# Feed-forward groups of 8, 8 and 6 chunk pairs, the last two products of an even group exchanged, and one plain pair fewer

## The chip, the cores and the metric

The kernel runs on one core of a Trainium2 chip. A core has TensorE (PE, matrix products; PEld is its weight load), VectorE (DVE), ScalarE (ACT), GpSimd (POOL) and SyncE (SP), which here only issues transfers. Engines have their own instruction queues and wait for each other through semaphores. SBUF is the on-chip memory, PSUM the small memory that TensorE writes to. The metric is the device time of one execution in microseconds; lower is better.

## The reference

One inference step of a two-layer network, on 128 context tokens and 512 latent tokens (640 in all) of width 1024. A layer normalises and modulates its input, projects it once, feeds four mixers (two attentions with local windows, a Fourier mixer, a differential attention), merges them with sigmoid gates, and ends in a SwiGLU feed-forward block of inner width 2816. What the change touches is this:

```python
p = h @ w_in                                   # 1024 -> 2304, columns for the four mixers
...
x = x + g1 * (jnp.sum(gates * up, axis=2) @ w_o)
h2 = rmsnorm(x, norm2_g) * (1.0 + sc2) + sh2
a, b = jnp.split(h2 @ w_ffn_in, 2, axis=-1)    # 2816 columns each
x = x + g2 * ((jax.nn.silu(a) * b) @ w_ffn_out)
```

Inputs and outputs are float32. All weights change from layer to layer; `DEPTH` is 2.

## The kernel before

Activations lie with channels on the 128 partitions: `x`, `H` (the normalised, modulated input) and so on have 8 rows of chunks of 128 channels and 640 tokens. Each large product is done in split float32: an operand is copied to a high part (ACT, type fp32r) and a low part (DVE: the difference), and three matmuls, high by high, high by low and low by high, stand for one. A matmul has 320 tokens as its moving width, `TH`, half of the 640.

**Plain chunks.** `chunk` multiplies one 128-column chunk of weights with all 8 rows of `H`: 8 x 3 x 2 halves = 48 matmuls. A pair of chunks (for SwiGLU the chunk of `a` and the chunk of `b` that belongs to it) takes 96. In blocks, a pair is a 2 x 2 block matrix times a 2 x 2 block matrix, eight block products.

**Fast pairs.** `fast_product` does a pair by a Strassen-Winograd scheme with seven block products P1 to P7 of 12 matmuls each, 84 in all. For it, DVE forms sums of the raw weight blocks (`weight_sums`, 4 of a pair, 512 wide), ACT and DVE split each of the seven operands (`fast_hi`, `fast_lo`) into a ring of `RING` = 6 places in `wr`, and once in a layer and stage the activations get four "turned" blocks: ACT forms `H`'s unsplit rows (`raw_rows`, 16 instructions), DVE subtracts blocks (`turned_sums`, 4 of 1280 elements), ACT and DVE split the four results (`turned_hi`, `turned_lo`). The results are the quarters C11, C12, C21, C22 of the pair. C11 = P1 + P2; U2 = P1 + P6 accumulates in the bank of P1; P5 comes on top (C22 = P7's copy + that), and P3 on top of that (C12); P7 and then P4 share another bank (C21 = the copy of U2 + P4's bank). Each step is read out by ACT or DVE before TensorE may add the next: P6 waits for `p1_out`, P5 for `u2_out`, P3 for `c22_out`, P4 for `p7_out`.

**Order of the products.** `ring_order` writes it out: P1 of pair 0, then for each pair P2, P6, P7, P5, P1 of the next pair, P3, P4. The first bank (`bank`) alternates with the parity of the pair between `lp[0]` and `lp[1]`; P2 is in `lp[0]`'s second half, P7 and P4 in `lp[1]`'s. `ring_places` gives the place in the ring of each operand: its number modulo 6, the last one moved to place 3 if that gives 0.

**Stages of a layer.** W_IN (3 plain pairs, then 6 fast pairs: group `FAST_IN`), the Fourier mixer and 40 attention steps with the gate and branch products filled in between, W_O, then the feed-forward block. It has 22 pairs in three groups A, B and C of 8, 7 and 7. Group A begins with 3 plain pairs (`first_pair` and `chunk`), and then 5 fast pairs. The hidden rows of a group go to `G`; after each group follow its output chunks OUT_A, OUT_B, OUT_C (`outward`): 8 chunks, each with one unit of 6 matmuls per pair of the group, alternating between `lp[0]` and `lp[1]`.

**What sets the order around the change.** The five instruction streams are written out by hand; nothing is scheduled by a planner. ACT and DVE each run `plain_hidden` once per plain pair of the feed-forward block, then per group the first operands, `fast_step` for each product, and `hidden_hi` and `hidden_lo` for the last hidden row. The first output weights are split by `out_first_hi` on ACT (it waits until the ring places under them have been used for the last time) and `weight_lo` on DVE (in the step of the second-last product). SP issues loads in program order: `raw_pair` loads the two raw chunks of a pair, the fourth raw buffer `wx` only once the turned blocks no longer need the room under it (`t_lo`). In layer 0 the modulation rows of layer 1 are computed in small matmuls (`modulate_half`, line 1033) behind P4 of some pairs of groups A and B, the last one behind the last P4.

## Time and profile before

| | |
|---|---|
| device time, median of 3 runs | 2202.97 us (2202.61 to 2203.21) |
| the profiled execution | 2201.25 us |
| its span, first to last instruction | 2199.5 us |
| mean granted TensorE clock | 0.996 |
| PE busy | 2137.2 us, 97% of the span, 15247 matmuls |
| DVE busy | 1309.4 us, 60% |
| ACT busy | 900.8 us, 41% |
| DMA queue 1 | 223.50 MB, 30.5% of 16 engines |

TensorE is busy nearly always, but matmuls are pipelined, and a short wait between two of them shows only as a bracket behind a row of the timeline: `[idle before <-releaser]`. The stretch from one row's start to the next row's start, against the number of matmuls in it, is a better measure than the busy time. "issue" as a releaser means that the profile shows nothing that was waited for.

### The profile page before, as it was taken

The page shows a single profiled execution, that of the slowest core. Times are in us where ns is not written, and L with a number is a line of the kernel's source. Part 1 is how long each engine was busy: PE and PEld are TensorE (multiplying, and loading weights), DVE is VectorE, ACT ScalarE, POOL GpSimd, SP SyncE. Part 2 cuts the span into 40 slices and gives each one's busy share as a digit, 9 for nine tenths or more (in the row PEclk, how much of TensorE's full clock was granted, in tenths as well). Part 3 has the DMA queues.
Part 4 walks back from the last instruction along what each step waited for, and adds up shares of the span by engine and source line. Part 5 has one row for each costly group of instructions (what it writes and reads, how often), then busy time and mean ns, then how long its engine had stood idle before and what let it go on. Part 6 is the DMA issues. An engine that isn't in the chain of part 4 may idle for free. (4 is left out here: it accounts for less than half of the span.)

```text
span 2199.5 us, 38208 instructions
## 1 busy us (share of the span) xinstructions
PE 2137.2 (97%) x15247; PEld 2012.3 (91%) x15247; DVE 1309.4 (60%) x2493; ACT 900.8 (41%) x1574; POOL 0.2 (0%) x4
## 2 busy tenths in 40 slices
PE   8999999999999999999999999999999999999997
PEld 7998887888998999999989988888899899999997
DVE  5665656665447737558466575566644575484764
ACT  4533443443326415425344344444433363252441
POOL 0000000000000000000000000000000000000000
PEclk9999999999999999999999999999999999999998
DMA  7633321112241422322454233111124132222222
GB/s 294 226 139 105 122 77 49 49 49 67 95 157 63 151 90 90 128 91 77 148 180 171 86 129 120 46 49 49 49 97 155 61 97 68 87 77 77 87 73 82
DMA packets 70774, 225.81 MB, mean 103 GB/s; under 512 B 6992, under 2 KB 13776, under 8 KB 70480
## 3 DMA queue, kind: packets, MB, share of 16 engines
q1 hardware_dynamic: 70608, 223.50, 30.5%
q8 instruction: 116, 1.90, 0.4%
q14 instruction: 50, 0.41, 0.1%
HBM read 215.48 MB, written 6.55 MB: 101 GB/s over the span
## 5 line engine op out<-in xcount | busy, mean ns | idle before, releaser
L755 PE MATMUL lp<-H,wr 128*128 128x320 f32 x4800 | 764.9, 313 | 14.2 <-DVE H L1611 8.0
L755 PEld LDWEIGHTS lp<-H,wr 128*128 128x128 f32 x4800 | 707.4, 188 | 41.5 <-issue 27.2
L1022 PE MATMUL lp<-H,wr 128*128 128x320 f32 x2256 | 350.7, 310 | 5.4 <-DVE tmp L1901 4.0
L1022 PEld LDWEIGHTS lp<-H,wr 128*128 128x128 f32 x2256 | 334.2, 188 | 12.2 <-issue 11.4
L755 PE MATMUL lp<-G,wr 128*128 128x320 f32 x2112 | 311.2, 309 | 3.2 <-issue 3.2
L755 PEld LDWEIGHTS lp<-G,wr 128*128 128x128 f32 x2112 | 309.8, 187 | 5.0 <-issue 5.0
L1239 ACT ACTIVATE wr<-wst 128x1280 fp32r<-128x1280 f32 (+2 forms) x136 | 153.5, 1129 | 179.1 <-PE lp L755 178.5
L1633 DVE TENSOR_TENSOR wr<-wst,wr 128x1280 fp32r<-128x1280 f32 (+2 forms) x152 | 198.3, 1305 | 40.9 <-ACT wr L1239 35.4
L1022 PE MATMUL lp<-TT,wr 128*128 128x320 f32 x1368 | 213.1, 308 | 2.1 <-issue 2.1
L1325 ACT ACTIVATE wr<-wst 128x512 fp32r<-128x512 f32 x256 | 159.6, 627 | 127.5 <-PE lp L1022 75.4
L1022 PEld LDWEIGHTS lp<-TT,wr 128*128 128x128 f32 x1368 | 203.7, 188 | 2.5 <-issue 2.5
L1653 DVE SCALAR_TENSOR_TENSOR x<-lp,mod,x 128x128 f32 (+3 forms) x192 | 72.6, 433 | 195.4 <-PE lp L755 195.4
L1872 DVE TENSOR_TENSOR wr<-wst,wr 128x512 fp32r<-128x512 f32 x256 | 173.4, 684 | 9.1 <-ACT wr L1325 8.9
L755 PE MATMUL lp<-BR,wr 128*128 128x320 f32 x960 | 161.1, 313 | 1.8 <-DVE tmp L1690 1.8
L755 PEld LDWEIGHTS lp<-BR,wr 128*128 128x128 f32 x960 | 143.3, 188 | 7.3 <-issue 3.0
L1281 ACT ACTIVATE prob<-ss,st 128x640 f32<-128x640 f32 (+1 forms) x88 | 59.8, 679 | 132.3 <-DVE st L1732 130.9
L1281 ACT ACTIVATE prob<-sp,st 128x640 f32<-128x640 f32 (+3 forms) x72 | 51.4, 714 | 130.0 <-DVE st L1728 119.1
L1260 ACT ACTIVATE tmp<-lp,vc 128x640 f32<-128x640 f32 x64 | 50.7, 792 | 120.9 <-PE lp L755 120.9
L1293 ACT ACTIVATE pts<-ss 128x640 f32<-128x640 f32 (+3 forms) x120 | 64.3, 571 | 64.5 <-PE ss L923 43.0
L1731 DVE TENSOR_REDUCE st<-ss 128x1 f32<-128x640 f32 (+1 forms) x88 | 59.4, 674 | 50.4 <-PE ss L896 37.8
L1528 ACT ACTIVATE tmp<-x 128x640 f32 (+1 forms) x32 | 23.6, 739 | 153.8 <-DVE x L1653 153.8
L1690 DVE SCALAR_TENSOR_TENSOR tmp<-tmp,lp 128x640 f32<-128x640 f32 x48 | 39.2, 816 | 69.6 <-PE lp L755 69.4
(202 smaller groups left out, 2121.5 us busy)
## 6 DMA issues: line engine op xcount, KB each, us to landing
wst<-wgu SPq DMA_DIRECT2D x64, 640.0 KB, 3.9
wst<-wff SPq DMA_DIRECT2D x72, 512.0 KB, 3.7
sm<-adb SPq DMA_DIRECT2D x13, 2048.0 KB, 8.3
wst<-win SPq DMA_DIRECT2D x30, 512.0 KB, 4.2
wst<-wfb SPq DMA_DIRECT2D x32, 448.0 KB, 3.3
bt<-bias SPq DMA_DIRECT2D x32, 320.0 KB, 3.4
adae<-adb SPq DMA_DIRECT2D x8, 1024.0 KB, 15.2
wst<-wo SPq DMA_DIRECT2D x16, 512.0 KB, 3.7
```

The source lines that it names most:

```text
L755: mm = pe.matmul(out[:, h, 0:TH], w[wi], act[:, ai, k, h * TH:(h + 1) * TH], start=first and i == 0, stop=last and i == 2)
L1022: mm = pe.matmul(bank(m, which), operand(g, i, wi)[:, k * P:(k + 1) * P], passing(g, which, ai, k), start=fresh and k == 0 and j == 0, sto ...
L1239: act.activation(wr[:, s, 0, 0:w], wst[:, s, 0:w], ACT.Copy).then_inc(w_hi[s], 1)
L1260: act.activation(halves(tmp[:, 2 + n % 2, :]), lp[0][:, :, 0:TH], ACT.Tanh, bias=vc[:, i:i + 1], scale=0.5).then_inc(drained[0], 1)
L1281: act.activation(prob[:, u, lo:hi], src, ACT.Exp, bias=nm[:, q:q + 1], scale=SC_DIFF if kind == "df" else 1.0, accum_out=rs[:, q:q + 1]).t ...
L1293: act.activation(pts[:, f % 2, lo:KEYS], sflat[u][:, lo:KEYS], ACT.Copy).then_inc(pt_out, 1)
L1325: act.activation(operand(g, i, 0), source(m, which), ACT.Copy).then_inc(op_hi, 1)
L1633: ve.tensor_tensor(wr[:, s, 1, 0:w], wst[:, s, 0:w], wr[:, s, 0, 0:w].bitcast(F32), ALU.subtract).then_inc(w_lo[s], 1)
L1653: m = ve.scalar_tensor_tensor(out=x[:, k, a:b], in0=lp[s][:, h, a - h * TH:b - h * TH], scalar=mod[:, gate + 2 * j + s, c:c + 1], in1=x[:, ...
L1690: ve.scalar_tensor_tensor(out=halves(mg[:, kd, :] if first else tmp[:, 1, :]), in0=gate, scalar=1.0, in1=up, op0=ALU.add, op1=ALU.mult).th ...
L1731: own.step(ve.tensor_reduce(mx, S[:, at_:at_ + KEYS - lo], AX.X, ALU.max))
L1872: ve.tensor_tensor(operand(g, i, 1), source(m, which), operand(g, i, 0).bitcast(F32), ALU.subtract).then_inc(op_lo, 1)
```

## The change

Five edits that belong together:

1. The feed-forward groups have 8, 8 and 6 pairs instead of 8, 7, 7, and group A has 2 plain pairs (`PLAIN_FF`) and 6 fast pairs instead of 3 and 5. W_IN keeps 3 plain and 6 fast pairs. So all four groups of fast pairs (6, 6, 8, 6) are even; before they were 6, 5, 7, 7.
2. In `ring_order` the last pair of an even group does P4 before P3. `ring_places` is as it was.
3. The one wait in front of the first output chunk for C11, C12 and C21 becomes two: `first_bank_free` before its use of `lp[0]`, which for an even group needs C12 only of the second-last pair, and `second_bank_free` before `lp[1]`. SP may load the first output weights one pair earlier.
4. ACT copies the first P1 of a group out (`first_product_out`) behind the fourth operand instead of behind the sixth.
5. The work on the turned blocks in the feed-forward block moves behind the second plain pair, and its order becomes 2, 3, 1, 4; `wx` is then loaded after the fourth turned block instead of the third.

```diff
-FA, FB, FC = 8, 7, 7
-PLAIN = 3
+FA, FB, FC = 8, 8, 6
+PLAIN, PLAIN_FF = 3, 2
...
-        order += [(m, P3), (m, P4)]
+        order += [(m, P3), (m, P4)] if m + 1 < pairs or pairs % 2 else [(m, P4), (m, P3)]
...
                         if r == 3 and g <= FAST_A:
-                            sy.wait_ge(t_lo, turned_set(l, g) + 3)
+                            sy.wait_ge(t_lo, turned_set(l, g) + (4 if g == FAST_A else 3))
...
+            def first_bank_free(l, g):
+
+                other = FAST[g] % 2 == 0
+                pe.wait_ge(c11_out, pairs_before(l, g, FAST[g]))
+                pe.wait_ge(c12_out, pairs_before(l, g, FAST[g] - other))
...
+            def first_product_out(l, g, m):
+
+                n = pairs_before(l, g, m)
+                act.wait_ge(prod, OPS * pairs_before(l, g, 0) + PLACE[g][m, P1] + 1)
...
+                act.activation(tmp[:, 1, 0:TH], bank(m, P1), ACT.Copy).then_inc(p1_out, 1)
...
                 def plain_hidden(i, s):
                     weight_lo(behind(l, FF_A, i, 0))
-                    if i == PLAIN - 1:
+                    if i == PLAIN_FF - 1:
                         fast_lo(l, FAST_A, 0)
                         weight_sums(l, FAST_A, 0, (2,))
                         fast_lo(l, FAST_A, 1)
                         fast_lo(l, FAST_A, 2)
+                        turned_lo(l, FAST_A, 1, 2)
...
-                plain_hidden(0, 0)
+                plain_hidden(0, 1)
+                weight_sums(l, FAST_A, 0, (1, 3))
                 turned_sums(l, FAST_A)
-                plain_hidden(1, 1)
-                for nth, which in enumerate((2, 3, 4)):
-                    turned_lo(l, FAST_A, nth + 1, which)
-                weight_sums(l, FAST_A, 0, (1, 3))
-                plain_hidden(2, 0)
-                turned_lo(l, FAST_A, 4, 1)
+                plain_hidden(1, 0)
...
                     fast_lo(l, g, 3)
+                    if g == FAST_A:
+                        turned_lo(l, g, 2, 3)
+                        turned_lo(l, g, 3, 1)
                     weight_sums(l, g, 0, (4,))
                     fast_lo(l, g, 4)
+                    if g == FAST_A:
+                        turned_lo(l, g, 4, 4)
```

The first place is DVE's queue where group A begins, in layer 0. Before, from the product of the last plain pair (line 2112) to C22 of the first fast pair (line 1901); `s1t<-wx` is the first weight sum of the second fast pair:

```order
L2112 TENSOR_TENSOR tmp<-lp,tmp 128x640 [waits drained0,lin1]
L2117 TENSOR_TENSOR G<-tmp,G 128x640 [waits a_hi,drained1]
L1951 TENSOR_TENSOR H<-mg,H 128x4x320 [waits t_hi]
L1872 TENSOR_TENSOR wr<-wst,wr 128x512 [waits op_hi]
L1866 TENSOR_TENSOR wst<-wst 128x512 [waits op_lo,w_sum]
L1872 TENSOR_TENSOR wr<-s1t,wr 128x512 [waits op_hi]
L1872 TENSOR_TENSOR wr<-wst,wr 128x512 [waits op_hi]
L1897 TENSOR_TENSOR tmp<-tmp,lp 128x320 [waits prod,p1_out,hid]
L1872 TENSOR_TENSOR wr<-wst,wr 128x512 [waits op_hi]
L1855 TENSOR_TENSOR s1t<-wx 128x512 [waits op_lo,ld_q3,ld_q2]
```

The same stretch of the change:

```order
L2137 TENSOR_TENSOR tmp<-lp,tmp 128x640 [waits drained0,lin1]
L2142 TENSOR_TENSOR G<-tmp,G 128x640 [waits a_hi,drained1]
L1896 TENSOR_TENSOR wr<-wst,wr 128x512 [waits op_hi]
L1975 TENSOR_TENSOR TT<-mg,TT 128x1280 [waits t_hi]
L1975 TENSOR_TENSOR H<-mg,H 128x4x320 [waits t_hi]
L1890 TENSOR_TENSOR wst<-wst 128x512 [waits op_lo,w_sum]
L1896 TENSOR_TENSOR wr<-s1t,wr 128x512 [waits op_hi]
L1975 TENSOR_TENSOR TT<-mg,TT 128x1280 [waits t_hi]
L1896 TENSOR_TENSOR wr<-wst,wr 128x512 [waits op_hi]
L1921 TENSOR_TENSOR tmp<-tmp,lp 128x320 [waits prod,p1_out,hid]
L1896 TENSOR_TENSOR wr<-wst,wr 128x512 [waits op_hi]
L1879 TENSOR_TENSOR s1t<-wx 128x512 [waits op_lo,ld_q3,ld_q2]
```

Three splits of turned blocks now stand between the product of the last plain pair and C11, where one stood; a fourth stands directly ahead of line 2137. Two of the three are of `TT`, which were done a plain pair earlier.

The second place is TensorE at the end of group C in layer 0: the products of the last pair behind its P2, and the first output chunk. Before (P6 and P7, P5 and P3 in one row, P4):

```order
L1022 MATMUL lp0<-TT_56,wr_89 128x320 x12
L1022 MATMUL lp1<-TT_56,wr_89 128x320 x12
L1022 MATMUL lp0<-H_52,wr_89 128x320 x24
L1022 MATMUL lp1<-TT_56,wr_89 128x320 x12
L755 MATMUL lp0<-G_55,wr_89 128x320 x42
```

And in the change (P6 and P7 in one row, P5, P4, P3):

```order
L1036 MATMUL lp1<-TT_56,wr_89 128x320 x24
L1036 MATMUL lp1<-H_52,wr_89 128x320 x12
L1036 MATMUL lp1<-TT_56,wr_89 128x320 x12
L1036 MATMUL lp1<-H_52,wr_89 128x320 x12
L756 MATMUL lp0<-G_55,wr_89 128x320 x36
```

P4 has moved between P5 and P3, and nothing of the last pair but P2 is in `lp0` any more.

The third place is ACT at the end of group B in layer 0. Before, with 7 pairs, from the copy of P7 on:

```order
L1351 ACTIVATE tmp_87<-lp1 128x320 [waits hid,prod]
L1325 ACTIVATE wr_89<-wst_88 128x512 [waits ld_q1,prod]
L1377 ACTIVATE wr_89<-wst_88 128x896 [waits prod,ld_w0]
L1357 ACTIVATE tmp_87<-lp0 128x320 [waits hid,prod]
L1382 ACTIVATE G_55<-tmp_87 128x640 [waits hid,prod]
```

And in the change, with 8 pairs:

```order
L1370 ACTIVATE tmp_87<-lp1 128x320 [waits hid,prod]
L1396 ACTIVATE wr_89<-wst_88 128x1024 [waits prod,ld_w0]
L1376 ACTIVATE tmp_87<-lp1 128x320 [waits hid,prod]
L1401 ACTIVATE G_55<-tmp_87 128x640 [waits hid]
```

The copy of the first output weights (line 1377, then 1396) has kept its place in the queue. The value of `prod` that it waits for does not show here: it is the last use of ring places 0 to 2. For 7 pairs that is product 45 of 49, for 6 pairs product 39 of 42, and for 8 pairs product 56 of 56.

## Rows read from the trace of the kernel before

**Rows 1.** Who waited for whom on PE: us in total, times, longest us.

```profile
PE lp L1022 <- DVE tmp L1901: 4.0, 6, 0.7
PE lp L755 <- issue: 3.2, 4, 0.8
...
PE lp L1022 <- DVE qk L1901: 1.3, 2, 0.7
```

**Rows 2.** Timeline of PE, end of group C, layer 0: start us, us, engine line.

```profile
1005.91 5.44 PE L1022 MATMUL lp<-H,wr 128*128 128x320 f32 x36
...
1018.23 5.44 PE L1022 MATMUL lp<-H,wr 128*128 128x320 f32 x36
...
1055.19 1.92 PE L1022 MATMUL lp<-H,wr 128*128 128x320 f32 x12
1057.79 2.00 PE L1022 MATMUL lp<-H,wr 128*128 128x320 f32 x12 [0.67 <-DVE tmp L1901]
1059.62 1.92 PE L1022 MATMUL lp<-TT,wr 128*128 128x320 f32 x12
1062.35 37.93 PE L755 MATMUL lp<-G,wr 128*128 128x320 f32 x257 [0.80 <-issue]
```

**Rows 3.** Timeline of PE, start of OUT_A, layer 0.

```profile
775.88 24.31 PE L755 MATMUL lp<-G,wr 128*128 128x320 f32 x164
```

**Rows 4.** Timeline of ACT, end of the W_IN group, layer 0: the copy of C12's kind.

```profile
165.73 0.44 ACT L1351 ACTIVATE qk<-lp 128x320 f32<-128x320 f32 x1 [1.27 <-PE lp L1022]
```

**Rows 5.** Timeline of DVE: splits of weights of two widths.

```profile
676.88 1.23 DVE L1633 TENSOR_TENSOR wr<-wst,wr 128x1024 fp32r<-128x1024 f32 x1 [2.32 <-ACT wr L1239]
...
1058.16 1.08 DVE L1633 TENSOR_TENSOR wr<-wst,wr 128x896 fp32r<-128x896 f32 x1
```

**Rows 6.** Timeline of ACT, feed-forward block of layer 0.

```profile
675.73 1.05 ACT L1239 ACTIVATE wr<-wst 128x1024 fp32r<-128x1024 f32 x1
...
694.20 3.58 ACT L1397 ACTIVATE TT<-mg 128x1280 fp32r<-128x1280 f32 x3
...
700.58 1.14 ACT L1325 ACTIVATE wr<-wst 128x512 fp32r<-128x512 f32 x2
```

**Rows 7.** Timeline of PE, plain pairs 2 and 3 and group A's start, layer 0.

```profile
678.16 28.82 PE L755 MATMUL lp<-H,wr 128*128 128x320 f32 x192 [0.43 <-DVE wr L1633]
...
706.96 3.77 PE L1022 MATMUL lp<-H,wr 128*128 128x320 f32 x24
711.76 3.76 PE L1022 MATMUL lp<-TT,wr 128*128 128x320 f32 x24 [1.03 <-issue]
```

**Rows 8.** Timeline of DVE, the same stretch of layer 0.

```profile
686.90 4.54 DVE L1946 TENSOR_TENSOR mg<-mg 128x1280 f32<-128x1280 f32 x3 [2.13 <-ACT mg L1389]
...
695.58 4.29 DVE L1951 TENSOR_TENSOR TT<-mg,TT 128x1280 fp32r<-128x1280 f32 x3
...
701.24 0.69 DVE L1872 TENSOR_TENSOR wr<-wst,wr 128x512 fp32r<-128x512 f32 x1
...
703.48 0.69 DVE L1872 TENSOR_TENSOR wr<-wst,wr 128x512 fp32r<-128x512 f32 x1 [0.16 <-ACT wr L1325]
707.02 0.82 DVE L2112 TENSOR_TENSOR tmp<-lp,tmp 128x640 f32<-128x640 f32 x1 [2.85 <-PE lp L755]
708.73 0.82 DVE L2117 TENSOR_TENSOR G<-tmp,G 128x640 fp32r<-128x640 f32 x1 [0.88 <-ACT G L1550]
...
714.63 0.68 DVE L1855 TENSOR_TENSOR s1t<-wx 128x512 f32<-128x512 f32 x1
...
717.77 0.48 DVE L1901 TENSOR_TENSOR tmp<-tmp,lp 128x320 f32<-128x320 f32 x1
```

**Rows 9.** The load of wx: landing of the first in layer 0; all feed-forward ones' median.

```profile
DMA to landing us min/median/max: 3.4/3.4/3.4
...
wx<-wff SPq DMA_DIRECT2D x16, 512.0 KB, 4.9
```

**Rows 10.** Stretches of PE: us, busy (x), granted clock, DMA share, GB/s.

```profile
1115.00:1118.40 3.40, 3.40 (x27) 0.50 0.76 235
```

More of the change, by code:

```diff
@@ L702, in _ @@
                 outward_weights(W_O, wo, 3)
-                for j in range(PLAIN):
+                for j in range(PLAIN_FF):
                     for s in range(2):
@@ L715, in _ @@
                     src = (wfa, wfb[:, :, :, 0:FB * P], wfb[:, :, :, FB * P:(FB + FC) * P])[g - FAST_A]
-                    for s in range(2):
-                        sy.wait_ge(op_lo, nth_op(l, g, FAST[g] - 1, (P3, P4)[s]))
+                    last = FAST[g] - 1
+                    for s, freed in enumerate(((last - 1, P4), (last, P3)) if last % 2 else ((last, P3), (last, P4))):
+                        sy.wait_ge(op_lo, nth_op(l, g, *freed))
                         weight(l, out, src, 0, s)
@@ L808, in fill @@
                     else:
+                        if (n, k) == (0, KD):
+                            second_bank_free(l, FAST_IN)
                         if k == KD:
@@ L1113, in _ @@
                         turn_of(c0, turn_at(l, c0))()
-                    if which == P4:
+                    if which == (P3 if m == FAST[FAST_IN] - 1 else P4):
                         turn_chunk(c0)
@@ L1132, in _ @@
                     mm.then_inc(f1, 1)
-                for out_of in (c11_out, c12_out, c21_out):
-                    pe.wait_ge(out_of, pairs_before(l, FAST_IN, FAST[FAST_IN]))
+                first_bank_free(l, FAST_IN)
                 fill(l, 0, "f")
@@ L1183, in _ @@
                 first_pair(l, FF_A, S_H2)
-                for j in range(1, PLAIN):
+                for j in range(1, PLAIN_FF):
                     for s in range(2):
@@ L1202, in outward @@
                         for s in range(2):
+                            if isinstance(j, int) and j == 0:
+                                (second_bank_free if s else first_bank_free)(l, g)
                             weights(l, out, j, s)
                             chunk(l, out, j, s, G_by_half, range(UNITS[out]), ready=None if s else ready)
-                    pe.wait_ge(c11_out, pairs_before(l, g, FAST[g]))
-                    pe.wait_ge(c12_out, pairs_before(l, g, FAST[g]))
-                    pe.wait_ge(c21_out, pairs_before(l, g, FAST[g]))
                     outward(0, inner)
@@ L1325, in fast_hi @@
                 act.activation(operand(g, i, 0), source(m, which), ACT.Copy).then_inc(op_hi, 1)
+            def first_product_out(l, g, m):
+                n = pairs_before(l, g, m)
+                act.wait_ge(prod, OPS * pairs_before(l, g, 0) + PLACE[g][m, P1] + 1)
+                if n:
+                    act.wait_ge(c11_out, n)
+                if g == FAST_A and m == 0:
+                    act.wait_ge(split, l * PER_SPL + SP0[S_GA] + PLAIN_FF - 1)
+                act.activation(tmp[:, 1, 0:TH], bank(m, P1), ACT.Copy).then_inc(p1_out, 1)
             def fast_step(l, g, i):
@@ L1334, in fast_step @@
                 if which == P1:
-                    if n:
-                        act.wait_ge(c11_out, n)
-                    if g == FAST_A and m == 0:
-                        act.wait_ge(split, l * PER_SPL + SP0[S_GA] + 2)
-                    act.activation(t1[:, 0:TH], A, ACT.Copy).then_inc(p1_out, 1)
+                    if m:
+                        first_product_out(l, g, m)
                 if which == P6:
@@ L1462, in _ @@
                             fast_hi(l, FAST_IN, o)
-                for o in range(RING // 2, RING):
+                fast_hi(l, FAST_IN, RING // 2)
+                first_product_out(l, FAST_IN, 0)
+                for o in range(RING // 2 + 1, RING):
                     fast_hi(l, FAST_IN, o)
@@ L1545, in plain_hidden @@
                     weight_hi(behind(l, FF_A, i, 1))
-                    if i == PLAIN - 1:
+                    if i == PLAIN_FF - 1:
                         for o in range(RING // 2):
                             fast_hi(l, FAST_A, o)
+                        turned_hi(l, FAST_A, 2)
+                        turned_hi(l, FAST_A, 3)
                     act.wait_ge(drained[1], 1 + l * PER_DR + D0[FF_A] + i + 1)
                     act.activation(G[:, i, 0, :], tmp[:, s, :], ACT.Copy).then_inc(a_hi, 1)
-                plain_hidden(0, 0)
+                plain_hidden(0, 1)
                 raw_rows(l, FAST_A, 24)
-                plain_hidden(1, 1)
-                for which in (2, 3, 4):
-                    turned_hi(l, FAST_A, which)
-                plain_hidden(2, 0)
-                act.wait_ge(lin[1], 1 + l * PER_DR + D0[FF_A] + PLAIN)
+                plain_hidden(1, 0)
+                act.wait_ge(lin[1], 1 + l * PER_DR + D0[FF_A] + PLAIN_FF)
                 turned_hi(l, FAST_A, 1)
@@ L1564, in _ @@
                             fast_hi(l, g, o)
-                    for o in range(RING // 2, RING):
+                    fast_hi(l, g, RING // 2)
+                    first_product_out(l, g, 0)
+                    if g == FAST_A:
+                        turned_hi(l, g, 4)
+                    for o in range(RING // 2 + 1, RING):
                         fast_hi(l, g, o)
```

25 lines of the change are left out of this document (14 added, 11 removed).

## The prediction

> **What bounds the kernel now.** TensorE does: it is busy 97% of the span. So I read first who TensorE waits for [rows 1], then its timeline around the ends and the start of a group, and only then DVE, ACT and the loads at the same times. The six waits on line 1901 plus two [rows 1] are one at the end of each of the eight fast groups; the four "issue" waits of line 755 stand before output chunks. Where no bracket stands, TensorE runs at its own pace: 84 matmuls, one fast pair, take 1018.23 - 1005.91 = 12.32 us, so a matmul takes 0.1467 us and a block product 1.76 [rows 2].
>
> **Stalls at a group's end.** P5 starts at 1055.19, P3 only at 1057.79: 2.60 us, of which 1.76 are work. With 0.07 more in the first matmuls after the wait (P3 to P4 is 1.83) the stall is 0.91 [rows 2]. It is made of a DVE read-out of 0.48 (as in rows 8, line 1901) and 0.42 of handing on. P4 to the first output matmul is 2.73 us: stall 0.97, with the restart 1.04 [rows 2]. The four "issue" waits say where that second one occurs: C in layer 0 and A, B, C in layer 1. In layer 0, A and B have modulation matmuls there, and OUT_A starts with no wait at all [rows 3].
>
> In the change P4 stands behind P5, and P3 finds C22 read out long ago. The 0.91 goes in all eight groups. What comes late next:
>
> - W_IN, twice. The transposes behind the last product now need C12 at once. ACT's copy of 0.44 [rows 4] and 0.42 of handing on: 0.86 comes back. Gain 0.1 each. **-0.2.**
> - C, twice. The first output weights are split by ACT while P4 runs and by DVE behind C21. P4's last result is there 0.16 after P3 starts; C21 0.4, a split of 768 columns 0.95 (from 0.16 less per 128 columns, rows 5), handing on 0.15: 1.7 of P3's 1.76. No stall. 2 x (0.91 + 1.04) = **-3.9.**
> - A. 1024 columns take 1.23 [rows 5], so 2.0 against 1.76: a stall of 0.3. Layer 1: -1.95 + 0.3. Layer 0: its modulation matmuls, now between P4 and P3, hide that; only 0.91 goes. **-2.6.**
> - B, with 8 pairs. The operands of its last two products lie in ring places 0 and 1, so ACT may copy the output weights only after the last product. 1.05 for 1024 columns [rows 6], 1.23 on DVE [rows 5], 0.42 + 0.05 of handing on: 2.75 us with TensorE idle. In both layers, since the modulation matmuls now end before P3. 5.5 against 0.91 + 1.95 before: **+2.6.**
>
> In all groups the last hidden row is ready about 3.2 us behind P3 (silu 0.44, product, copy and difference of 0.8 each as in rows 8, handing on), and it is wanted 5 units x 0.88 = 4.4 us behind the start of the chunk at the earliest. Output chunks of C get shorter, 5.28 us for 6.16; nothing in the trace waits for their weights. I count both as nothing.
>
> **One plain pair fewer.** Pairs 2 and 3 take 28.7 us for their 192 matmuls (28.82 less the 0.16 that the last one drains, rows 7), waits for weights included; one is 14.3, and a fast pair is 12.32. 2 x 2.0 = **-4.0.** This is all that the arithmetic gives.
>
> **The head of group A.** This is where the sum is decided. Layer 0, all times as in the trace of before. The second plain pair starts at 678.16 as now, so P1 starts at 692.4 and P6 could at 692.4 + 3.52 = 695.9. Before, the turned blocks had 14 us more. Step by step:
>
> 1. The four subtractions end at 691.4, the last three after a wait of 2.13 us for ACT's raw rows [rows 8], which start no earlier now. Two weight sums now stand before them, and their load (now issued behind the split at 680.1) delays them a little: 691.6.
> 2. First three operands and a sum: from 701.24 to 704.17 now [rows 8], so 694.5. Turned block 2: ACT 1.2 [rows 6], DVE 1.43 [rows 8]: 696.5. Then the product of the last plain pair.
> 3. From that product (707.02) to P6 (711.76) it is 4.74 now [rows 7, 8]. Two operand copies leave this stretch on ACT, 0.52 each [rows 6]: 3.7. **P6 at 700.2, 4.3 us late.**
> 4. DVE splits operand 4 at 699.8, then turned 3, turned 1, a sum, operand 5, turned 4: 0.6 + 1.4 + 1.4 + 0.6 + 0.6 + 1.5, end at 705.9. P5 waits for U2, which stands in ACT's queue behind the silu of C11, and C11 behind all this on DVE: about 707.9. P6 and P7 would be done at 703.7, so another 4.2 us.
> 5. `wx` is only now loaded. Issue at about 706.05, landing 3.4 (this very load, alone) to 4.9 (median) later [rows 9]; I take 3.8, near the first, since only one more load runs beside it: 709.85. DVE's queue stands at `s1t<-wx` from 707.5.
> 6. From `s1t<-wx` (714.63) to the end of C22 (717.77 + 0.48) it is 3.6 now [rows 8]: 713.5. **P3 at 713.65.** Without stalls it would be at 692.4 + 6 x 1.76 = 702.95.
>
> So the head costs 10.7 us of idle TensorE against 1.3 now (711.76 - 706.96 = 4.80, less 3.52, rows 7): +9.4, rounded down to 9.3 for C22 of the first pair, which was near its limit too. Two layers: **+18.6.** Behind P3 DVE has 3.5 us to catch up and does.
>
> **Bounds.** With the load in 3.4 the head costs 9.0, with 5.3 (two loads sharing the engines) 10.8. If DVE's queue alone ruled, it would be 7.0. The B end costs 2.3 to 3.1, by a weight split of 896 columns [rows 5] or one more handing on.
>
> **Sum.** -0.2 - 3.9 - 2.6 + 2.6 - 4.0 + 18.6 = +10.5 us. The span would be 2210.0 and that execution 2211.8; the median of the runs is 1.7 above the profiled execution, so I say **2213.5 us**, for bounds of the terms 2209 to 2217.
>
> **Rivals.**
>
> *The head is covered (faster).* If the turned blocks are ready as P6 and P5 come, that is, if the head costs no more than the 1.3 it does now, the sum is -8.1: 2194.9. For it: DVE idles 2.1 us in front of the subtractions and 2.9 in front of line 2112 [rows 8]. Against: these idle times lie before ACT's raw rows and behind the turned splits, and between 691.6 and C22 DVE has some 17 us of work for TensorE's 10.6. The change wins if the head costs less than 8.1 / 2 = 4.05 more per layer than now. 13%.
>
> *DVE's queue rules, not the load.* If `wx` lands before DVE asks, P3 is 2.3 earlier in each layer: 2208.9. 10%.
>
> *B does not stall.* If the ring places do not bind, 2 x 2.75 less: 2208. 4%.
>
> *The clock falls.* TensorE runs at full clock in nearly the whole span, but once, behind mostly narrow matmuls, the granted clock was 0.50 (1.2 GHz) for 3.4 us [rows 10]. The two idle stretches of over 4 us in each head are longer than any wait that this trace has behind its first matmul. A fall behind P6 or P5 would be free: P3 waits for the load anyway, with 2.3 us in hand. One behind P3 would lose half of 3.4: +1.7 per layer, 2216.9. 8%. The Trainium skill ("TensorE: Matmul & The Clock Gate", section "Why this matters for your kernels") says that an idle gap of some length between bursts of matmuls puts the engine back to half clock. No such gap within a dense stretch is in this trace; if the rule holds here the falls come, but behind the gap, so mostly where they are free.
>
> *Halfway.* ACT and DVE dovetail better than I laid them out and the head costs 3 to 5 more than now: 2201 to 2205, no change or nearly. 5%.
>
> My own case has 60%, from 2209 to 2217.
>
> **Chances and range.** About 0.2%, 4.4 us, is what a measurement of this kernel can tell from no change. Faster 0.13 (the first rival); within it 0.05; slower 0.82 (own case, load, B, clock). The range takes in the load and ring rivals and a slow load with a clock fall: 2203 to 2221.
>
> **What would show it.** In the new timeline of TensorE: idle before P6 of group A of about 4 us in both layers (step 3), of 4 before P5 (step 4), with U2's copy ending just before, and 2 before P3, released by line 1925; on DVE, a wait for a load of `wx` in front of `s1t<-wx` (step 5); 2.7 before the first output chunk of B, and none before C's; no wait between P5 and the next product at any group's end; and at the end of W_IN a wait of 0.8 before the transposes. I am wrong if P6 of group A starts within 2 us of P2's end, or if `s1t<-wx` finds its load landed; the first turns the sign, the second takes 4.6 us off.

## The result, and the profile after

| | before | after |
|---|---|---|
| median of the runs, us | 2203.09 (4 runs, 2202.61 to 2204.62) | 2216.03 (4 runs, 2213.70 to 2218.91) |
| ratio, 95% interval | | 1.0057 (1.0045 to 1.0069) |
| profiled execution, us | 2201.25 | 2215.45 |
| its span, us | 2199.5 | 2213.7 |
| its mean granted clock | 0.996 | 0.990 |

The change makes the kernel slower, by 12.6 us by the ratio (9.9 to 15.2). The forecast was 2213.5: it added 10.5 to the profiled execution and 1.7 more for the median. Between the two profiled executions the difference is 14.2.

**The head of group A.** TensorE's timeline, first layer 0, then layer 1 (start us, us, engine line; [idle before it <- who ended it]):

```profile
692.53 3.77 PE L1036 MATMUL lp<-H,wr 128*128 128x320 f32 x24
700.16 6.20 PE L1036 MATMUL lp<-TT,wr 128*128 128x320 f32 x24 [3.87 <-ACT tmp L1347]
707.80 3.76 PE L1036 MATMUL lp<-H,wr 128*128 128x320 f32 x24 [1.43 <-DVE wr L1896]
713.23 2.00 PE L1036 MATMUL lp<-H,wr 128*128 128x320 f32 x12 [1.67 <-DVE tmp L1925]
...
1788.90 6.26 PE L1036 MATMUL lp<-TT,wr 128*128 128x320 f32 x24 [3.98 <-ACT tmp L1347]
1796.55 3.75 PE L1036 MATMUL lp<-H,wr 128*128 128x320 f32 x24 [1.38 <-DVE wr L1896]
1802.23 1.99 PE L1036 MATMUL lp<-H,wr 128*128 128x320 f32 x12 [1.93 <-DVE tmp L1925]
```

In [rows 7] the first pair's P6 waits once, and then everything runs. Now there are three waits: before P6 (700.16), P5 (707.80) and P3 (713.23). From P1 to P3 it is 20.70 us in layer 0, and 21.09 in layer 1 (from 1781.14), for six products, which take 10.56: 10.1 and 10.5 us are lost. Of these, 2.4 are no wait: P6 and P7 take 6.2 us instead of 3.76; their clock is below.

The same stretch on DVE, which answers to [rows 8]:

```profile
700.38 1.48 DVE L1975 TENSOR_TENSOR TT<-mg,TT 128x1280 fp32r<-128x1280 f32 x1
701.78 1.48 DVE L1975 TENSOR_TENSOR H<-mg,H 128x1280 fp32r<-128x1280 f32 x1
...
704.39 1.48 DVE L1975 TENSOR_TENSOR TT<-mg,TT 128x1280 fp32r<-128x1280 f32 x1
...
706.40 0.48 DVE L1921 TENSOR_TENSOR tmp<-tmp,lp 128x320 f32<-128x320 f32 x1
...
709.46 0.69 DVE L1879 TENSOR_TENSOR s1t<-wx 128x512 f32<-128x512 f32 x1 [1.98 <-issue]
```

The three turned splits (the low parts of turned blocks 3, 1 and 4) of 1.48 us each stand between the last plain row's work and C11 (706.40), one behind another. Then DVE waits for `wx`. SyncE's queue shows why: the load leaves only when the last turned block is split, and lands 3.4 us later.

```profile
705.95 0.33 SPq L577 DMA_DIRECT2D wx<-wff  x1
```

**P1 in layer 1.** In front of the head's first product there is a new wait too, in this layer alone. Elsewhere, before and after, P1 starts 0.13 or 0.14 us behind the start of the small matmuls ahead of it, here 0.98:

```profile
1780.16 0.38 PE L852 MATMUL ss<-con,grow 128*128 128x128 f32 x2
1781.14 3.78 PE L1036 MATMUL lp<-H,wr 128*128 128x320 f32 x24 [0.60 <-DVE wr L1896]
```

DVE splits that operand late because its queue stood 4.52 us (3.54 in layer 0) in front of the first of the two weight sums that now stand ahead of the turned sums, waiting for its load.

**The end of group B.** The first output matmul in layers 0 and 1, with 2.80 us from the end of the last product (2.64 of them in the bracket):

```profile
944.99 5.24 PE L756 MATMUL lp<-G,wr 128*128 128x320 f32 x25 [2.64 <-issue]
...
2023.81 6.39 PE L756 MATMUL lp<-G,wr 128*128 128x320 f32 x23 [2.64 <-issue]
```

At the end of C nothing waits any more ([rows 2] had 0.67 and 0.80 there):

```profile
1075.10 1.92 PE L1036 MATMUL lp<-H,wr 128*128 128x320 f32 x12
1076.94 8.31 PE L756 MATMUL lp<-G,wr 128*128 128x320 f32 x55
```

**The clock.** Stretches of TensorE: us, busy (x), granted clock, DMA share, GB/s.

```profile
698.80:705.60 6.80, 5.44 (x20) 0.50 0.00 0
944.60:947.90 3.30, 2.91 (x11) 0.50 0.51 158
2023.20:2029.90 6.70, 6.09 (x23) 0.50 0.46 137
1128.90:1132.20 3.30, 3.23 (x12) 0.50 1.01 416
1285.90:1289.20 3.30, 3.18 (x13) 0.50 0.00 0
1787.70:1794.40 6.70, 5.50 (x21) 0.50 0.00 0
```

TensorE runs at 1.2 GHz (a granted clock of 0.50) behind the waits of both heads and of both ends of B, behind a wait of 2.61 us where layer 1 begins, and once in layer 1's attention, behind one of 1.57. Before had [rows 10] where layer 1 begins, and one stretch more, from 22.8 to 26.2 us, that the prediction, which says "once", overlooked. The changed kernel has that one as well, and both kernels are at 0.50 in their last microseconds, when TensorE has nothing left to do.

### The profile page after: what moved, and what is told of

Read it like the earlier page. It is cut to its first block and busy times, and to the rows that moved or that the text cites. A ratio compares the mean times of both kernels' runs of the same rounds, so it can differ in the third digit from the quotient of the medians.

```text
span 2213.7 us, 38238 instructions
## 1 busy us (share of the span) xinstructions
PE 2141.4 (97%) x15223; PEld 2019.7 (91%) x15223; DVE 1320.5 (60%) x2517; ACT 907.3 (41%) x1592; POOL 0.2 (0%) x4
## 5 line engine op out<-in xcount | busy, mean ns | idle before, releaser
L756 PE MATMUL lp<-H,wr 128*128 128x320 f32 x4608 | 738.3, 314 | 13.5 <-DVE H L1635 7.5
L756 PEld LDWEIGHTS lp<-H,wr 128*128 128x128 f32 x4608 | 682.0, 189 | 39.6 <-issue 28.1
L1036 PE MATMUL lp<-H,wr 128*128 128x320 f32 x2352 | 365.6, 310 | 7.0 <-DVE tmp L1925 3.6
L1036 PEld LDWEIGHTS lp<-H,wr 128*128 128x128 f32 x2352 | 348.6, 188 | 13.9 <-DVE wr L1896 8.6
L1036 PE MATMUL lp<-TT,wr 128*128 128x320 f32 x1440 | 229.3, 313 | 7.8 <-ACT tmp L1347 7.8
L1036 PEld LDWEIGHTS lp<-TT,wr 128*128 128x128 f32 x1440 | 219.4, 192 | 8.3 <-issue 8.3
L1251 ACT ACTIVATE wr<-wst 128x1024 fp32r<-128x1024 f32 (+2 forms) x132 | 149.2, 1131 | 183.1 <-PE lp L756 182.2
L1657 DVE TENSOR_TENSOR wr<-wst,wr 128x1024 fp32r<-128x1024 f32 (+2 forms) x148 | 193.4, 1307 | 42.3 <-ACT wr L1251 33.9
L1896 DVE TENSOR_TENSOR wr<-wst,wr 128x512 fp32r<-128x512 f32 x260 | 176.4, 684 | 10.6 <-ACT wr L1337 10.5
```

The costliest lines, as they stand in the source:

```text
L756: mm = pe.matmul(out[:, h, 0:TH], w[wi], act[:, ai, k, h * TH:(h + 1) * TH], start=first and i == 0, stop=last and i == 2)
L1036: mm = pe.matmul(bank(m, which), operand(g, i, wi)[:, k * P:(k + 1) * P], passing(g, which, ai, k), start=fresh and k == 0 and j == 0, sto ...
L1251: act.activation(wr[:, s, 0, 0:w], wst[:, s, 0:w], ACT.Copy).then_inc(w_hi[s], 1)
L1657: ve.tensor_tensor(wr[:, s, 1, 0:w], wst[:, s, 0:w], wr[:, s, 0, 0:w].bitcast(F32), ALU.subtract).then_inc(w_lo[s], 1)
L1896: ve.tensor_tensor(operand(g, i, 1), source(m, which), operand(g, i, 0).bitcast(F32), ALU.subtract).then_inc(op_lo, 1)
```

## The experiments

Each kernel was timed with before on the same chip. A group's length is taken from its P1 to the first output matmul, off the timeline; for A it is 89.03 us in layer 0 and 84.90 in layer 1 in the changed kernel.

### Is it the head? Three plain pairs again

```
-PLAIN, PLAIN_FF = 3, 2
+PLAIN, PLAIN_FF = 3, 3
```
(and the head's order as in before: four turned splits spread over three plain rows)

> Three plain pairs in group A again, with the order of before at its head; the groups stay at 8, 8 and 6, and the exchange stays where the count of fast pairs is even (not in A, which has five). In the stretch from the second plain pair to the start of OUT_A the changed kernel is 5.6 us longer than before in layer 0 and 7.0 in layer 1, so 12.6 in all. Theory (the head of group A makes the loss): those 12.6 go, P6 of group A waits 1.3 us in both layers as before, and the time is 2203.4, +0.0 to +0.2% of before: what is left is IN -0.1, C -3.6, B +3.4 and some 2 us of clock. Without the clock falls behind B's wait it is -1.5 us (0.999). Rival (the two added or removed pairs matter only by their arithmetic, and the loss is in B, C and the clock): taking a fast pair out and a plain pair in costs 2.0 a layer, so 2220, 1.008 of before.

Measured: 2202.75 (11 runs), ratio 1.0000 (0.9991 to 1.0009). The head:

```profile
707.60 3.77 PE L1036 MATMUL lp<-H,wr 128*128 128x320 f32 x24
...
715.68 5.52 PE L1036 MATMUL lp<-H,wr 128*128 128x320 f32 x36 [0.56 <-DVE wr L1895]
```

One short wait, P3 without any. With the plain pair back, all that the change loses is gone (12.6 us): the loss is in the head. P6 doesn't wait 1.3, as expected, but 0, which fits edit 4, by which ACT copies P1 out earlier. This kernel puts back the plain pair and the order of the turned blocks together; no run has two plain pairs with the order of before, so how the loss divides between the missing pair and the new order isn't shown.

### What makes the head wait: DVE's queue, the load, or both

Short splits: DVE computes 16 of 320 columns of the low parts of turned blocks 3, 1 and 4, and TensorE reads the high parts in their place.

```
-                ve.tensor_tensor(turned_block(g, which, 1), TSRC[which], ...
+                n = 16 if g == FAST_A and nth > 1 else TH
+                ve.tensor_tensor(turned_block(g, which, 1)[:, :, 0:n], TSRC[which][:, :, 0:n], ...
```

> The changed kernel in which DVE computes the low parts of the turned blocks 3, 1 and 4 in the feed-forward groups only for 16 of 320 columns, and P7, P5 and P4 read the high part where they read the low one, at the same cost. So DVE has 3 x 1.3 us less to do between P6's operands and C11. Theory (DVE's queue makes the wait in front of P5, and with it the issue of wx and P3): P6 still starts 4.0 us late, P5 follows P7 without a wait of more than 0.5 us, wx is issued 3.9 us earlier, and P3 starts 4 us earlier: -8 in both layers, 2208, 1.0021 of before. Rival (ACT's chain decides P5): the wait in front of P5 stays above 3 us and the time moves by less than 2: 1.0050 or more. Rival (P3 waits for the load alone, whose issue hangs on another queue): P5 comes early but P3 where it was, 1.0057.

Measured: 2210.42, ratio 1.0030 (1.0018 to 1.0042), 5.9 us below the changed kernel.

```profile
694.42 3.79 PE L1037 MATMUL lp<-H,wr 128*128 128x320 f32 x24
702.18 6.26 PE L1037 MATMUL lp<-TT,wr 128*128 128x320 f32 x24 [3.98 <-ACT tmp L1348]
708.28 5.69 PE L1037 MATMUL lp<-H,wr 128*128 128x320 f32 x36
```

The waits before P5 and P3 are gone (0.17 us is left before P3 in layer 1): DVE's queue made the one before P5 directly. The one before P3 went with it, but `wx` is also issued 3.1 us earlier behind P1, so this run alone can't tell queue from load there. P6 waits as before. But of the 8 us, the groups give only 2.68 and 3.35: P5 comes behind P6 and P7, and those run at 1.2 GHz (6.26 us for 24 matmuls). The expectation took off 4 us a layer without asking what comes last then.

A place of its own for the fourth raw block:

```
-            return wst_flat[...] if r < 3 else wx[:]
+            return wst_flat[...] if r < 3 else wy[:] if g == FAST_A else wx[:]
...
-                        if r == 3 and g <= FAST_A:
+                        if r == 3 and g == FAST_IN:
```

> The changed kernel with the fourth raw block of group A in a place of its own, so that its load waits for no turned block and lands long before DVE asks for it (sqacc moves to another address to make room). Theory (the load of wx decides P3 of the first pair): DVE's 1.98 us in front of s1t<-wx go in each layer, P3 starts at 711.25 instead of 713.23 in layer 0, and the time is 2216.0 - 4.0 = 2212.0, 1.0039 of before. Rival (DVE's queue decides, and the load only happens to land then; or C11's and U2's chain in front of P5 does): no more than 0.3 us a layer, 1.0057.

Measured: 2213.95, ratio 1.0044 (1.0029 to 1.0058).

```profile
695.30 3.77 PE L1037 MATMUL lp<-H,wr 128*128 128x320 f32 x24
702.96 5.06 PE L1037 MATMUL lp<-TT,wr 128*128 128x320 f32 x24 [3.89 <-ACT tmp L1348]
710.60 5.52 PE L1037 MATMUL lp<-H,wr 128*128 128x320 f32 x36 [2.58 <-DVE wr L1897]
```

P5 stands where it did (15.30 us behind P1; 15.27 in the changed kernel), and P3 follows with no wait, 18.82 behind P1 instead of 20.70. That is the expected 1.9 in layer 0, and 2.2 in layer 1. Group A is 0.99 and 2.16 us shorter, and over all the runs it is 2.9 instead of 4.0, within the interval. So the load decides P3, and DVE's queue P5.

Both together:

> Both edits of e3_fourth_raw_place and e8_short_turned_splits. Theory (queue and load are in series): they add up to 12 us less what the arithmetic allows; P3 cannot start before P7 and P5 are through, 705.4 + 0.5 in layer 0 against 713.2 in the changed kernel, so 7.3 per layer at most and the 6 that the two edits give: 2204, 1.0003 of before, with only P6's wait of 4 us left. Rival (in parallel): the larger of the two, 1.0021.

Measured: 2206.14, ratio 1.0013 (1.0003 to 1.0023), but with a spread from 2202.3 to 2212.8. Group A takes 85.73 and 81.35 us, only 0.6 and 0.2 less than with the short splits alone. By the trace the two edits work in parallel, since without the queue P6 and P7 at 1.2 GHz come last; by the times they add up to 9.7. Which of the two holds isn't settled: only one execution has a trace, and it was among the slowest of these. The four executions with a mean granted clock of 0.993 took 2202.3 to 2204.3, those at 0.989 and 0.990 took 2206.2 to 2212.8, so much of the spread goes with the clock.

### Does the wait before P6 count?

ACT's copy of P1, for which P6 waits, goes ahead of the last plain row's copy:

```
                         turned_hi(l, FAST_A, 3)
+                        first_product_out(l, FAST_A, 0)
                     act.wait_ge(drained[1], 1 + l * PER_DR + D0[FF_A] + i + 1)
```

> The changed kernel with ACT's copy of P1 of group A's first pair (line 1347) ahead of its copy of the last plain hidden row, so that P6 waits only for turned block 2. P6 then starts at about 697.0 in layer 0 instead of 700.16. Theory (what stands in front of P5 and P3 is DVE's queue and the load; P6's wait of 4 us lies beside it and adds nothing): P5 and P3 start where they did, the waits in front of P7 and P5 grow by what P6's loses, and the time is that of the changed kernel within 1 us, 1.0057. Rival (the waits of the head are in series, as the prediction counted them one behind the other): 3.1 us less in both layers, 2209.8, 1.0030.

Measured: 2217.65, ratio 1.0065 (1.0051 to 1.0079).

```profile
695.28 3.78 PE L1036 MATMUL lp<-H,wr 128*128 128x320 f32 x24
699.59 1.99 PE L1036 MATMUL lp<-TT,wr 128*128 128x320 f32 x12 [0.52 <-DVE TT L1977]
704.90 2.94 PE L1036 MATMUL lp<-TT,wr 128*128 128x320 f32 x12 [3.33 <-DVE TT L1977]
710.69 7.85 PE L1036 MATMUL lp<-H,wr 128*128 128x320 f32 x36 [2.85 <-DVE wr L1898]
```

P6 comes 3.3 us earlier (4.31 behind P1 instead of 7.63), and P5 not at all (15.41 behind P1). So as long as DVE's queue is as it is, the wait before P6 costs nothing of its own; it lies beside that queue.

### The clock in the head

```
                 if which == P6:
+                    if g == FAST_A and m == 0:
+                        for _ in range(8):
+                            pe.matmul(ss[1][:, 1, 0:2 * P], ones, con[:, 0:2 * P], start=True, stop=True)
```

> The changed kernel with eight extra f32 matmuls of 256 columns (not read) in the wait in front of P6 in group A's head, in both layers; by the 0.458 us each took in e5_filled_wait they take 3.67 of its 4.0 us. Theory (the granted clock of 0.50 on P6 and P7 comes behind that wait and costs nothing, since P5 waits for DVE and ACT anyway): P6 and P7 take 3.8 us instead of 6.2, P5 waits 3.9 us instead of 1.4, P3 starts where it did, the mean granted clock rises from 0.991 to 0.994, and the time stays at 1.0057. Rival (the fall delays the chain from P6 to P5): 1 to 2.4 us less in both layers, 1.0035 to 1.005.

Measured: 2218.53, ratio 1.0071 (1.0057 to 1.0084). That is 3.1 us above the changed kernel, with overlapping intervals, and far from the rival's 1.0035 to 1.005.

```profile
700.07 3.89 PE L1039 MATMUL lp<-TT,wr 128*128 128x320 f32 x24
707.76 8.00 PE L1039 MATMUL lp<-H,wr 128*128 128x320 f32 x36 [3.79 <-DVE wr L1899]
```

and the clock behind the wait before P5:

```profile
706.80:713.50 6.70, 5.74 (x22) 0.52 0.84 227
```

P6 and P7 take 3.9 us, as expected, and P5 waits 3.8; but the mean granted clock doesn't rise (0.990): it falls behind that wait instead. There too most of it is free, since P3 waited for the load anyway: P4 comes 22.87 and 23.06 us behind P1, against 22.53 and 22.92 in the changed kernel (group A: 90.05 and 85.01). The theory that it was free on P6 and P7 holds; that it would be gone when this wait is filled doesn't.

Both, short splits (so again without the low parts of three turned blocks) and a filled wait:

> Both edits of e8_short_turned_splits and e12_filled_head. In e8_short_turned_splits P6 and P7 took 6.1 us at the lower clock and P5 followed at once, so there the fall should cost 2.4 us in both layers. Theory (a fall of the clock is free only as long as another wait ends later): P6 and P7 take 3.8 us, and the time is that of e8_short_turned_splits less 4.8 or less, as far as P5 then waits for U2: 2205.7 to 2208, 1.001 to 1.002 of before. Rival (the fall comes elsewhere instead): 1.0030 as e8_short_turned_splits.

Measured: 2211.42, ratio 1.0029 (1.0018 to 1.0040), as with the short splits alone.

```profile
700.78 3.79 PE L1040 MATMUL lp<-TT,wr 128*128 128x320 f32 x24 [0.41 <-ACT tmp L1351]
705.20 3.75 PE L1040 MATMUL lp<-H,wr 128*128 128x320 f32 x24 [0.63 <-DVE wr L1900]
710.88 3.42 PE L1040 MATMUL lp<-H,wr 128*128 128x320 f32 x12 [1.93 <-DVE tmp L1929]
```

The 2.4 us of P6 and P7 are won, and lost before and in P3: it waits 1.93 for C22 behind the load of `wx` (DVE stands 2.24 us in front of `s1t<-wx`), and runs at 1.2 GHz itself (3.42 for 2.00). So the rival had the time, and the fall of the clock is only a part of it.

### The end of group B

Other ring places for the last two operands:

```
     if places[-1] == 0:
         places[-1] = RING // 2
+    if places[-1] == 1:
+        places[-2:] = RING // 2, RING // 2 + 1
```

> The changed kernel with the operands of the last two products of group B in ring places 3 and 4 instead of 0 and 1, so that ACT can copy the first output weights during the last product as in C. Theory (the places make the wait of 2.80 us in front of OUT_B): the wait goes in both layers, 5.5 us; and if the granted clock of 0.50 that follows in OUT_B (1.4 us in layer 0, 2.8 in layer 1) hangs on that wait, another 4.2 go: 2216.0 - 9.7 = 2206.3, 1.0015 of before. Rival 1 (the clock falls there for another reason): -5.5, 2210.5, 1.0034. Rival 2 (the wait is ACT's queue or the load, not the places): the same time as the changed kernel, 1.0059.

Measured: 2211.49, ratio 1.0038 (1.0024 to 1.0052), 4.2 below the changed kernel.

```profile
943.09 2.03 PE L1038 MATMUL lp<-H,wr 128*128 128x320 f32 x12
944.96 2.21 PE L758 MATMUL lp<-G,wr 128*128 128x320 f32 x14
```

The wait is gone, OUT_B takes 56.3 and 56.4 us, and its clock is 1.00. In the profiled execution it is 7.0 less, but over the runs only what rival 1 gives (1.0034), and the theory's 1.0015 lies outside the interval: the price of the clock behind B, 4.2 us in one execution, isn't in the median in full. The mean granted clock of the runs is no higher either (0.991 in both).

The wait filled instead:

```
+                    if g == FAST_B:
+                        for _ in range(6):
+                            pe.matmul(ss[1][:, 0, 0:2 * P], ones, con[:, 0:2 * P], start=True, stop=True)
                     outward(0, inner)
```

> The changed kernel with six extra matmuls of 256 f32 columns (their results are never read) in front of OUT_B's first chunk in both layers. By the rate of the f32 matmuls elsewhere they take some 2.5 us, so they lie within the wait of 2.80 us. Theory (the idle of 2.80 us brings the granted clock of 0.50 at the start of OUT_B, and this is what the prediction left out): OUT_B takes 56.4 us in both layers instead of 57.7 and 59.2, the clock stays 1.00 there, and the time falls by 4.2 to 2211.8, 1.0040 of before, with the idle time of TensorE gone from the books but not from the span. Rival (the clock falls whatever TensorE does there, or its price was not in OUT_B): no change, 1.0059; if the extra matmuls end after the weights are ready, up to 1 us more.

Measured: 2215.99, ratio 1.0054 (1.0041 to 1.0068), no change.

```profile
947.18 2.75 PE L1223 MATMUL ss<-con 128*128 128x256 f32 x12
949.98 2.29 PE L756 MATMUL lp<-G,wr 128*128 128x320 f32 x14
```

(Each of the six extra matmuls shows as two.) Clock behind it, in both layers, and in a stretch of the attention of layer 0 behind a wait of 2.20 us:

```profile
950.00:957.00 7.00, 7.00 (x48) 1.00 0.48 152
2027.60:2034.00 6.40, 6.40 (x44) 1.00 0.54 156
197.40:204.00 6.60, 5.88 (x24) 0.50 0.00 0
```

OUT_B takes 56.4 us in both layers, as expected (57.74 and 59.20 in the changed kernel). But this execution ran at 1.2 GHz at 197 us, where the changed kernel and before, as profiled, did not (1.00 there). Behind one and the same short wait the lower clock comes in some executions and not in others, so one execution's price for it isn't a term.

### The exchange

```
-        order += [(m, P3), (m, P4)] if m + 1 < pairs or pairs % 2 else [(m, P4), (m, P3)]
+        order += [(m, P3), (m, P4)]
```

> The changed kernel with P3 before P4 at the end of every group again; all else as changed, the separate waits for the two banks too. Theory (each exchange takes out the wait of 0.91 us between P5 and P3, and the second wait of before went by the separate bank waits): 0.91 comes back at the ends of A, B and C in both layers, 0.3 less in A of layer 1, and 0.1 in W_IN: +5.3 us, 2221.3, 1.0081 of before; P3 starts 2.6 us behind P5 at each group's end. Rival (the exchange also carries the second wait, 1.04 at C and A of layer 1): +8.5, 1.0096. Rival (the exchange only moves the wait behind the last product): 0 to +1, 1.0057 to 1.006.

Measured: 2220.55, ratio 1.0077 (1.0064 to 1.0090): 4.4 us above the changed kernel, against 5.3. The end of A in layer 1:

```profile
1870.46 2.00 PE L1036 MATMUL lp<-H,wr 128*128 128x320 f32 x12 [0.67 <-DVE tmp L1925]
1872.29 1.92 PE L1036 MATMUL lp<-TT,wr 128*128 128x320 f32 x12
1874.05 3.24 PE L756 MATMUL lp<-G,wr 128*128 128x320 f32 x21
```

The first wait is back and the second isn't: the exchange is worth the 0.91 at each end (group B is 1.25 and 0.91 us longer than in the changed kernel, C 0.84 in both layers; A 1.9 in both, in layer 1 with its P3 and P4 at 1.2 GHz). So the second wait went by edit 3, of which the separate waits for the two banks are the part in TensorE's queue. Both rivals are out.

### Versions meant to win

Three plain pairs and free ring places (both diffs are above):

> Both edits of e1_three_plain and e2_ring_places: three plain pairs in group A, and free ring places at the end of B. Theory (head, ring places and clock behind B's wait are separate costs and add up): 2203.4 less 5.5 and less the clock that e1_three_plain still loses behind B (about 2 to 4): 2194 to 2196, 0.996 to 0.997 of before, so faster than both kernels. Rival (the end of B is bound by ACT's copies, not the places): as e1_three_plain. Rival (the clock falls elsewhere instead, since their number and not their place is what costs): 2198 to 2200.

Measured: **2196.68 (8 runs), ratio 0.9973 (0.9962 to 0.9983)**. It beats both kernels: 6.1 us under the same kernel without the ring places, for 5.5 of wait. The expectation had counted on 2 to 4 more for the clock behind B; they didn't come, or hardly. OUT_B follows the last product, which starts at 936.81, with no wait:

```profile
938.68 2.51 PE L758 MATMUL lp<-G,wr 128*128 128x320 f32 x16
```

Two plain pairs, all the above mended, and the turned splits on GpSimd:

```
+        @block.gpsimd
+        def _(po):
+            for l in range(L):
+                for nth, which in ((2, 3), (3, 1), (4, 4)):
+                    ...
+                    po.tensor_tensor(turned_block(g, which, 1), TSRC[which], ..., ALU.subtract).then_inc(t_lo, 1)
```

> A version meant to win: the changed kernel with two plain pairs, the ring places of e2_ring_places, the raw place of e3_fourth_raw_place, the copy of e10_early_copy, and the low parts of turned blocks 3, 1 and 4 of group A computed by the idle GpSimd instead of DVE. Theory (head = DVE's queue plus load): with C11 read out at 702.2 P5 starts at 703.3 and P3 at about 707 in layer 0, so the head costs 4.1 us instead of 10.1, and the sum of the prediction's terms becomes -0.2 - 3.9 - 2.6 - 2.9 - 4.0 + 5.6 = -8.0: 2195, 0.9964 of before. If GpSimd takes over 3.5 us for a block of 1280 columns, or holds up DVE while it runs, or the clock falls on P6 and P7 with nothing to hide it (2.4 a layer), 2198 to 2203. Rival (something else than DVE's queue holds the head): above 2208.

Measured: 2211.89, ratio 1.0038 (1.0024 to 1.0051), no better than the changed kernel with the ring places alone. (No run has all the other edits with the splits on DVE.) GpSimd and DVE:

```profile
701.39 3.48 POOL L1622 TENSOR_TENSOR H<-mg,H 128x1280 fp32r<-128x1280 f32 x1
704.83 3.35 POOL L1622 TENSOR_TENSOR TT<-mg,TT 128x1280 fp32r<-128x1280 f32 x1
```

```profile
698.27 0.82 DVE L2155 TENSOR_TENSOR tmp<-lp,tmp 128x640 f32<-128x640 f32 x1
699.96 2.16 DVE L2160 TENSOR_TENSOR G<-tmp,G 128x640 fp32r<-128x640 f32 x1 [0.87 <-ACT G L1577]
702.04 3.37 DVE L1912 TENSOR_TENSOR wr<-wst,wr 128x512 fp32r<-128x512 f32 x1
705.34 3.39 DVE L1906 TENSOR_TENSOR wst<-wst 128x512 f32<-128x512 f32 x1
```

DVE's two operations of 0.68 us take 3.4, each until GpSimd's current one is through, and one of 0.82 takes 2.16. So DVE loses 6.7 us for the 4.4 that were taken off it, and P7 waits 5 us for an operand. The product of `lp` and `tmp` at 698.27, of which one input lies in PSUM, keeps its 0.82 beside GpSimd's first subtraction (from 698.50, 2.94 us). Group A is longer than in the changed kernel, 91.09 and 85.56. Of the cases told beforehand it was the one in which GpSimd holds DVE up, but at a far higher price than the 2198 to 2203 given to it; the time alone would have pointed to the rival (above 2208).

## Why the prediction came out right, step by step

The terms against the two profiled executions, which sum to their difference:

| term | forecast | measured |
|---|---|---|
| end of W_IN | -0.2 | -0.2 |
| a plain pair for a fast one | -4.0 | -2.9 |
| group A: head +18.6, end -2.6 | +16.0 | +15.5 |
| group B and OUT_B | +2.6 | +7.5 |
| group C and OUT_C | -3.9 | -5.8 |
| the rest | 0 | +0.1 |
| sum | +10.5 | +14.2 |

A stage here runs from its first product to that of the next, so the row of C also holds the start of layer 1 and the end of the kernel. Of group A's 15.5, the ends are -0.9 and -1.6 (a stall of 0.39 is left in layer 1, forecast 0.3), so the head is +18.0 against 18.6. Of B's 7.5, 3.4 lie in the group and 4.1 in OUT_B.

- **Head, steps 1 to 3.** P6 was to come at 700.2 and came at 700.16, released by ACT's copy, as the steps had it. Right in time; but the early copy showed that this wait adds nothing. The prediction names it among the costs ("another 4.2 us" in step 4), though its sum, taken from the time of P3, doesn't depend on it.
- **Step 4.** C11 stands behind the three turned splits, and P5 was to come at about 707.9: 707.80. The short splits took this wait away, so the cause is shown.
- **Step 5.** Issue at 706.05, landing at 709.85: 705.95, and DVE goes on at 709.46. A place of its own took this wait away. The rival that DVE's queue rules and the load doesn't (10%) is out.
- **Step 6.** P3 at 713.65: 713.23. The head was to lose 10.7 a layer and loses 10.1 and 10.5. The prediction counted all of it as idle; 2.4 of it is P6 and P7 at 1.2 GHz, in place of waiting for P5.
- **End of B.** 2.75 forecast, 2.80 measured; the ring places are its cause (6.1 us with three plain pairs and 4.2 with two, for 5.5). That rival (4%) is out too.
- **End of W_IN.** 0.8 forecast before the transposes, 0.78 measured (0.62 in the bracket).
- **One plain pair fewer.** The arithmetic is right: between W_IN's group and A layer 0 is 14.49 us shorter, for a pair of 14.35. In layer 1 it is 13.06. Of the 1.4 that are missing, 0.84 are P1's new wait for DVE, which the prediction left out (its step 1 let the load delay DVE "a little" and P1 not at all), and some 0.55 the 1.2 GHz at 1285.9, where before had none. In the other kernels with two plain pairs P1 of layer 1 starts 0 to 1.6 us late, in those with three never.
- **The mis-sized term is the clock.** I had put it in the head, with a chance of 8%, as free on P6 and P7 and at 1.7 a layer behind P3. It fell in both heads, on P6 and P7, and was free there, as argued. What the prediction left out are the short waits: OUT_B took 1.4 and 2.8 us more at 1.2 GHz in the profiled execution. The rule of the Trainium skill on idle gaps ("TensorE: Matmul & The Clock Gate", section "Why this matters for your kernels") was weighed for the waits of 4 us only; the trace agrees with it for those, in both layers, and shows falls behind 2.80 too.
- **How much of it is in the median.** Each kernel has one trace, so its price for the clock is one draw. But eight other kernels have the same empty wait in front of OUT_B (e1_three_plain, e3_fourth_raw_place, e4_no_exchange, e8_short_turned_splits to e12_filled_head). Their two stretches of OUT_B take 1.3 to 1.6 us more than twice 56.4 in six of them and 3.1 in two; in the four kernels where that wait is gone or filled, both take 56.3 to 56.4. So 4.2 was a dear execution, and an estimate from these is 1.3 to 3.1 us, mostly about 1.5. That the filled wait (e5_filled_wait) won no time neither shows nor excludes so little. Over all runs, before has a mean granted clock of 0.994 (46 runs; its profiled execution, at 0.996, was at the upper end) and the changed kernel 0.991 (4 runs). The difference of 0.003 is 0.003 x 2214 / 0.5 = 13 us at the lower clock, about the two stretches of 6.8 in the heads, which cost next to nothing (e12_filled_head); that these are the difference is argued and not shown.
- **Group C.** The groups are 3.6 us shorter than the pairs account for (3.9 forecast), and OUT_C is as long as its matmuls in both kernels. In layer 0 another 1.1 comes behind OUT_C: there before has the stretch of [rows 10] in its small matmuls. The changed kernel has its own at 1128.9, a little later, where nothing is lost by it (50.44 us from there to the fast pairs, 50.43 before). The 1.1 left in layer 1 lies between OUT_C's start and the end of the kernel and is not traced to a cause.

By the ratio the change costs 12.6 us (9.9 to 15.2), and the sum said 10.5: inside. The 2.1 between them may be the clock behind B and P1's wait, both left out, but no run shows that. That sum and time lie so close is in part luck: against the two profiled executions the terms are off by +1.1 (the pair), -0.5 (A), +4.9 (B) and -1.9 (C), and the errors of the last two partly cancel.

The edits that show the terms one by one also agree. Head out: 12.6 us less, where 18.6 - 4.0 - 1.4 = 13.2 were forecast (A has no exchange there and keeps, of its 2.6, only the 1.2 of the separate bank waits). Ring places: 5.5 forecast, 4.2 and 6.1 measured. Exchange: 5.3 forecast, 4.4 measured.

## What to carry to other kernels

Work taken off the bounding engine may be the cover of others' work: 14.3 us of plain matmuls hid four splits, a load and a copy here, and the 2.0 us of arithmetic saved cost 9 of waiting. Before removing such a piece, lay out the queues of the other engines behind it, to the first product that needs each result. Of several waits in a row, find the one that ends last: here the longest (4 us, before P6) was worth nothing, and when those behind it were taken away, P6 and P7 came last and kept the 2.4 us a layer that they lost by the lower clock.

## What the runs showed of the hardware

- **GpSimd against DVE.** While GpSimd runs a subtraction of 1280 columns (2.94 to 3.48 us; DVE needs 1.48), a DVE operation with two inputs in SBUF takes 3.4 us instead of 0.68. The Trainium skill ("SBUF — State Buffer", section "Who interferes with whom") says that a DVE instruction with two inputs in SBUF contends with a GpSimd instruction that reads SBUF, and that the port pair they share is an exclusive lock. The trace agrees: DVE's three slow operations end at 702.12, 705.41 and 708.73, each 0.5 to 0.7 us behind the end of a GpSimd one (701.44, 704.87, 708.18), which is about what such an operation takes alone, and the product with an input in PSUM isn't slowed. ACT's copies in the same stretch keep their 0.61.
- **The lower clock moves.** When it is filled with matmuls, a wait no longer has 1.2 GHz behind it, but the next wait of 3.8 us has (head), or another of 2.20 us far away in some executions. The mean granted clock of the kernels with two plain pairs is 0.988 to 0.993 and that of the two with three 0.993, nearly before's 0.994. Among the executions of before, the six at 0.996 took 2200.6 to 2201.6 us and the nine at 0.992 took 2205.3 to 2206.6.
- **Spread.** The changed kernel's times spread over 5.2 us in 4 runs; before's, over 2.0 us in its own 4 runs, spread over 5.9 in 18 runs beside the first experiments.
